# Token sums of a mixture-of-experts layer: one table in memory, or two that are added at the end

## The chip, the cores and the metric

One core of a Trainium2 chip runs the whole kernel in one launch. The metric is device time in microseconds (us), the median of several executions. An engine's instructions run in order; engines and transfers meet at semaphores. The engines are called TensorE (PE), VectorE (DVE), ScalarE (ACT), GpSimd (POOL) and SyncE (SP, which here only issues transfers).

## The reference

One layer of a streaming encoder over 1024 tokens of 1024 float32 values. A block of mixers comes first (it ends in a layer norm whose result is called h1 below), then a mixture-of-experts (MoE) block:

```python
idx, w = route(h1)                  # 6 of 64 experts for each token, and weights
for block of <=128 tokens of one expert e:
    xb  = h1[tok]                                   # gather of rows
    hid = silu(xb @ wg[e]) * (xb @ wu[e])           # 1024 -> 256, twice
    acc = acc.at[tok].add((hid @ wd[e]) * w)        # scatter-add of rows
shared = (silu(h1 @ sg) * (h1 @ su)) @ sd
out = layer_norm(alpha * h1 + acc + shared)         # alpha = 2 ** 0.25
```

A token is in six experts, so six rows are added to its sum, from six different blocks.

## The kernel before

The sums live in a table in memory, `sums` (1024 rows of 1024 float32, 4 KB each). The table is begun with `alpha * h1 + shared` (`begin_sum`, L2253 to L2259; for the last of the eight token tiles with `alpha * h1` alone, whose shared part is added in the finish). h1 itself is stored beside it (`keep_rows`, L2249) as the source of the gathers.

**Expert blocks.** There is a first block for each of the 64 experts (0 to 63), one block ahead for an expert with over 128 tokens (64), and a loop for the rest that runs at least once. Blocks 4 to 59 are a hardware loop over four blocks at a time. For block b:

- SP loads three weight planes of 1 MB (`load_gate_up` L2691 and L2692, `load_down` L2697) into a ring of four slots; the loads for b + 5 and b + 4 go out as blocks b + 1 and b are done with their slots.
- VectorE makes the list of row numbers (L3165 to L3182), the one-hot matrix for a later block (L3160), and turns the gathered rows (`turn_rows`, L3212).
- GpSimd issues four gathers of a quarter row each (`gather_rows`, L3198), for block b + 3, and after them the scatter-add of block b - 1 (`scatter_rows`, L3206).
- TensorE does the up products (L3219, 16 matmuls), the down products of the block before (L3235, 8 matmuls) and two transposes (L3227).
- ScalarE and VectorE scale one half each of the down products into a result tile (`result`, ACT L3040 and DVE L2935). There are two result tiles, so result b first waits until the scatter of b - 2 has landed (`stored[b % 2]`).

The scatter of block b has a wait of its own: that the scatter of b - 1 has landed, since both add into the same table and may hold the same rows:

```python
if has(i, c, -1):
    pool.wait_ge(stored[(c + 1) % 2], 16 * (half(i, c) + c % 2))
```

ScalarE and VectorE run their instructions in a fixed order, so whatever holds a result also holds ScalarE's copy of the turned hidden tile (L3033), VectorE's lists, and behind them `turn_rows` (L3212), on which the next up products wait.

**Finish.** When the last scatter has landed (`ended`), SP issues eight loads of `sums`, one for each token tile (L3278). For tiles 0 to 6 the layer norm starts from the loaded tile; for tile 7 TensorE first adds it to the shared products (L3298 and L3303). Each tile then takes a sum (ACT L3387) and a sum of squares (ACT L3390), two full-width VectorE steps (`gain` L3337 and `bias` L3347, each on 128 x 1024 values with two tensor inputs), some steps on one column (L3326, L3330, L3342, L3364), and a store (L3281). GpSimd has nothing to do there.

## Time and profile before

| | |
|---|---|
| median of 3 executions | 2057.23 us (2054.04 to 2058.53) |
| the profiled execution | 2054.86 us, span 2053.1 us |
| TensorE busy | 1992.9 us, 97% of the span |
| VectorE, GpSimd, ScalarE busy | 55%, 38%, 25% |
| expert blocks, first up product to last down product | 1268.5 to 2012.7 us |
| finish, first load of sums to the end of the span | 2020.2 to 2053.1 us |

The span is the time between the first and the last instruction; the profiled execution's own time is 1.8 us longer. A busy TensorE means that matmuls follow each other; it does not say whether the stage could start the next one sooner. The DMA share is how busy the core's 16 DMA engines were, on average; GB/s is what they moved.

### The profile page before, as it was taken

What the parts mean: (1) busy time and instruction counts of PE and PEld (TensorE: products, weight loads), DVE (VectorE), ACT (ScalarE), POOL (GpSimd) and SP (SyncE); (2) the same over time, 40 slices, a digit from 0 to 9 for tenths busy, and PEclk for the clock granted to TensorE, in tenths of its full rate; (3) what the DMA queues carried; (4) which work ended last, traced back from release to release, by engine and by line L of the source; (5) the groups of instructions that cost most, each with busy time, mean ns of one, the idle gap of its engine ahead of it and who ended that gap; (6) DMA issues with size and microseconds to landing.
All of it is one profiled execution on the core that took longest, in us unless ns stands there. A gap on an engine that the chain in (4) does not pass through costs nothing.

```text
span 2053.1 us, 23779 instructions
## 1 busy us (share of the span) xinstructions
PE 1992.9 (97%) x7241; PEld 1005.4 (49%) x7242; DVE 1134.7 (55%) x3064; ACT 505.2 (25%) x1103; POOL 781.3 (38%) x717
## 2 busy tenths in 40 slices
PE   8999999999999999999999999999999999999994
PEld 6444667575544444444445554444444444444441
DVE  6221546776622222344776757966666666666645
ACT  3111554452312222224331221111111111111114
POOL 1762005622122221215990002654555545454531
PEclk9999999999999999999999999999999999999997
DMA  5421000011132222135257014999999999999964
GB/s 148 125 96 41 21 21 21 22 47 47 41 129 77 77 82 75 49 114 175 96 201 285 31 42 151 361 362 361 354 363 355 369 350 355 350 341 355 339 216 172
DMA packets 129639, 370.45 MB, mean 180 GB/s; under 512 B 33712, under 2 KB 65668, under 8 KB 103832
## 3 DMA queue, kind: packets, MB, share of 16 engines
q1 hardware_dynamic: 103960, 314.83, 41.3%
q0 software_dynamic: 23520, 54.61, 10.5%
q8 instruction: 44, 0.72, 0.1%
q10 hardware_dynamic: 2080, 0.01, 0.1%
q14 instruction: 35, 0.29, 0.0%
HBM read 320.57 MB, written 68.17 MB: 189 GB/s over the span
## 4 chain that ended last, share of the span: by engine, by line
PE 25%; DMA 20%; issue 4%; POOL 3%; DVE 3%; POOLq 0%; ACT 0%; SPq 0%; DVEq 0%
DMA sums<-arena,row_to 19%; PE banks L3219 9%; PE banks L2300 4%; PE banks L3235 4%; PE banks L2347 2%; POOL arena L2136 2%; PE banks L2014 2%; PE banks L279 1%; PE banks L2364 1%; PE banks L2323 1%; DVE arena L3212 1%; DVE index L3182 1%; DMA arena<-in_w_router_dram 0%; DVE arena L3337 0%; PE banks L3227 0%
## 5 line engine op out<-in xcount | busy, mean ns | idle before, releaser
L3219 PE MATMUL banks<-arena 128*128 128x512 f32 x1056 | 467.7, 596 | 3.9 <-issue 3.2
L3198 POOL DMA_INDIRECT arena<-h_rows,index x268 | 282.5, 1054 | 133.4 <-issue 78.8
L3219 PEld LDWEIGHTS banks<-arena 128*128 128x128 f32 x1056 | 197.4, 192 | 228.4 <-issue 228.4
L1720 PE MATMUL banks<-arena 128*128 128x512 f32 x672 | 299.0, 594 | 1.0 <-ACT arena L323 1.0
L3235 PE MATMUL banks<-arena 128*128 128x512 f32 x528 | 237.6, 593 | 1.3 <-ACT arena L3033 0.8
L3206 POOL DMA_INDIRECT sums<-arena,row_to x66 | 109.0, 1652 | 268.4 <-DMA sums<-arena,row_to 229.0
L279 PE MATMUL banks<-arena 128*128 128x512 f32 x416 | 192.1, 599 | 2.2 <-PEq L108 2.2
L1720 PEld LDWEIGHTS banks<-arena 128*128 128x128 f32 x672 | 123.1, 190 | 135.5 <-issue 133.9
L3212 DVE STREAM_TRANSPOSE arena<-arena 128x1024 f32<-128x1024 f32 x66 | 133.7, 2026 | 57.6 <-PE banks L3219 57.5
L3182 DVE TENSOR_SCALAR index<-row 32x1 uint32<-32x1 f32 x1072 | 155.2, 145 | 17.1
L3235 PEld LDWEIGHTS banks<-arena 128*128 128x128 f32 x528 | 100.1, 190 | 126.5 <-issue 124.8
L777 PE MATMUL banks<-arena 128*128 128x512 f32 x336 | 145.0, 593 | 0.2 <-DVE arena L689 0.2
L285 PE MATMUL banks<-arena 128*128 128x256 f32 (+1 forms) x640 | 143.8, 366 | 0.0
L2935 DVE TENSOR_SCALAR arena<-banks,weight 128x512 f32<-128x512 f32 x64 | 48.0, 751 | 160.5 <-DMA sums<-arena,row_to 117.2
L3040 ACT ACTIVATE arena<-banks,weight 128x512 f32<-128x512 f32 x64 | 44.0, 687 | 325.2 <-DMA sums<-arena,row_to 239.1
L2014 PE MATMUL banks<-arena 128*128 128x512 f32 x280 | 120.6, 592 | 0.1
L285 PEld LDWEIGHTS banks<-arena 128*128 128x128 f32 x640 | 105.4, 190 | 19.2 <-issue 10.1
L2300 PE MATMUL banks<-arena 128*128 128x512 f32 x256 | 112.7, 594 | 1.5 <-POOL arena L2136 1.4
L279 PEld LDWEIGHTS banks<-arena 128*128 128x128 f32 x416 | 74.5, 191 | 74.3 <-issue 72.8
L777 PEld LDWEIGHTS banks<-arena 128*128 128x128 f32 x336 | 63.5, 190 | 80.3 <-issue 78.4
L3028 ACT ACTIVATE arena<-banks 128x256 f32<-128x256 f32 x65 | 24.9, 383 | 298.9 <-PE banks L3219 284.0
L2014 PEld LDWEIGHTS banks<-arena 128*128 128x128 f32 x280 | 53.1, 190 | 67.5 <-issue 64.8
(414 smaller groups left out, 2424.0 us busy)
## 6 DMA issues: line engine op xcount, KB each, us to landing
arena<-in_w_exp_gate_dram SPq DMA_DIRECT2D x66, 1024.0 KB, 7.1
arena<-in_w_exp_up_dram SPq DMA_DIRECT2D x66, 1024.0 KB, 10.6
arena<-in_w_exp_down_dram SPq DMA_DIRECT2D x66, 1024.0 KB, 16.4
arena<-in_w_in_dram SPq DMA_DIRECT2D x26, 1024.0 KB, 5.3
gates<-arena SPq DMA_DIRECT2D x60, 256.0 KB, 2.0
arena<-gates SPq DMA_DIRECT2D x15, 1024.0 KB, 7.6
arena<-h_rows,index POOLq DMA_INDIRECT x268
arena<-in_x_dram SPq DMA_DIRECT2D x8, 512.0 KB, 5.8
```

The source lines that it names most:

```text
L279: mm = pe.matmul(bank[0:width], w[:, q, col:col + width], g.hT[:, q, at * HALF:(at + 1) * HALF], start=(q == 0), stop=(q == KT - 1))
L285: mm = pe.matmul(bank[:, m * width:(m + 1) * width], g.hT[:, k, (at + m) * P:(at + m + 1) * P], w[:, k, col:col + width], start=(k == 0), ...
L777: mm = pe.matmul(block_bank(n, b), left[:, k, :], right[:, k, :], start=(alone and k == 0), stop=(k == 3), skip_group_check=True)
L1720: mm = pe.matmul(gate_bank(n, b), left[:, k, :], right[:, k, :], start=(alone and k == 0), stop=(k == 3), skip_group_check=True)
L2014: mm = pe.matmul(product_bank(n, c), lhs[:, k, :], rhs[:, k, :], start=(alone and k == 0), stop=(k == deep[b] - 1), skip_group_check=True)
L2300: mm = pe.matmul(bank[:, mix_bank(m) + h, :], merged[:, k, m * P:(m + 1) * P], wout[k][:, h * HALF:(h + 1) * HALF], start=(k == first), st ...
L3182: ins = dve.tensor_scalar(g.index[32 * b:32 * b + 32, k, q:q + 1], g.row[32 * q:32 * q + 32, k, :], 4.0, float(b), ALU.mult, ALU.add)
L3198: return pool.indirect_dma_start(w.x[k][:, 256 * q:256 * (q + 1)], None, rows, bass.IndirectOffsetOnAxis(ap=g.index[:, k, q:q + 1], axis=0 ...
L3206: return pool.indirect_dma_start(g.sums, bass.IndirectOffsetOnAxis(ap=g.row_to[:, b:b + 1], axis=0), w.y[k], None, bounds_check=last, oob_ ...
L3212: return dve.transpose(w.xT.rearrange("p k (q n) -> p q k n", q=4), w.x[k].rearrange("p (q n k) -> p q k n", q=4, k=KT))
L3219: mm = pe.matmul(g.bank[:, 2, :].rearrange("p (a f) -> p a f", a=2), xT[:, k, :], wgu[:, :, k, :], start=(k == 0), stop=(k == KT - 1))
L3235: mm = pe.matmul(g.bank[:, 4 + h, :], hidT[:, k, :], wdn[:, k, h * HALF:(h + 1) * HALF], start=(k == 0), stop=(k == 1))
```

## The change

There are two tables, `sums0` and `sums1`. Even blocks scatter into the first and odd blocks into the second, so the scatter of b waits for b - 2 and no longer for b - 1. The rest blocks go into the first.

The second table is begun with h1 itself: `keep_rows` stores each tile of h1 twice, into `h1_rows` and into `sums1`. The first is begun with `(alpha - 1) * h1 + shared`. All who waited for the store of h1 now wait for both.

In the finish SP issues sixteen loads, two for each tile, and GpSimd adds the second to the first in place (`tensor_tensor`, 128 x 1024 float32). What waited for the load of a tile now waits for that sum (`both`).

```diff
         def keep_rows(m):
             sp.wait_ge(s["b"], m + 1)
-            sp.dma_start(g.h1_rows[m * P:(m + 1) * P, :], base[:, m, :]).then_inc(h1_stored[m], 16)
+            for rows in (g.h1_rows, g.sums[1]):
+                sp.dma_start(rows[m * P:(m + 1) * P, :], base[:, m, :]).then_inc(h1_stored[m], 16)
...
         def scale(m):
-            act.wait_ge(h1_stored[m], 16)
-            act.activation(base[:, m, :], base[:, m, :], ACT.Copy, scale=ALPHA).then_inc(s["scaled"], 1)
+            act.wait_ge(h1_stored[m], 32)
+            act.activation(base[:, m, :], base[:, m, :], ACT.Copy, scale=ALPHA - 1.0).then_inc(s["scaled"], 1)
...
-                if has(i, c, -1):
-                    pool.wait_ge(stored[(c + 1) % 2], 16 * (half(i, c) + c % 2))
-                else:
+                if has(i, c, -2):
+                    pool.wait_ge(stored[c % 2], 16 * half(i, c))
+                elif not has(i, c, -1):
                     pool.wait_ge(g.sums_begun, 64)
                     pool.wait_ge(g.sums_last, 48)
-                scatter_rows(g, pool, w, c % 2, c % 4).then_inc(stored[c % 2], 16)
+                scatter_rows(g, pool, w, c % 2, c % 4, g.sums[c % 2]).then_inc(stored[c % 2], 16)
...
     def sync(sp):
         sp.wait_ge(ended, 16)
         for m in range(NT):
-            sp.dma_start(z(m), g.sums[m * P:(m + 1) * P, :]).then_inc(sum_in[m], 16)
+            for to, rows in ((z(m), g.sums[0]), (other(m), g.sums[1])):
+                sp.dma_start(to, rows[m * P:(m + 1) * P, :]).then_inc(sum_in[m], 16)
...
         def first_tile():
-            dve.wait_ge(sum_in[0], 32)
+            dve.wait_ge(s["both"], 1)
...
             if m < EARLY:
-                act.wait_ge(sum_in[m], 32)
+                act.wait_ge(s["both"], m + 1)
...
     def gpsimd(pool):
-        pass
+        for m in range(NT):
+            pool.wait_ge(sum_in[m], 48)
+            pool.tensor_tensor(z(m), z(m), other(m), ALU.add).then_inc(s["both"], 1)
```

`sum_base` waits for 32 and scales by `ALPHA - 1.0` in the same way as `scale`, and TensorE's wait before L3298 becomes a wait on `both`.

On SP, where the layer's rows are stored, the program before reads (the last three tiles; `h_rows` here is the table of h1):

```order
L2251 DMA h_rows<-arena 128x1024
L2259 DMA sums<-arena 128x1024
L2251 DMA h_rows<-arena 128x1024
L2259 DMA sums<-arena 128x1024 x4
L2691 DMA arena<-in_w_exp_gate_dram 128x2048
```

and now:

```order
L2252 DMA h_rows<-arena 128x1024
L2252 DMA sums<-arena 128x1024
L2260 DMA sums<-arena 128x1024
L2252 DMA h_rows<-arena 128x1024
L2252 DMA sums<-arena 128x1024
L2260 DMA sums<-arena 128x1024 x4
L2692 DMA arena<-in_w_exp_gate_dram 128x2048
```

One store more stands behind each store of h1, ahead of the begun sums and of the weights of the third expert. No other instruction has moved.

## Rows read from the trace of the kernel before

**Rows 1.** The page, busy time by engine.

```profile
PE 1992.9 (97%) x7241; PEld 1005.4 (49%) x7242; DVE 1134.7 (55%) x3064; ACT 505.2 (25%) x1103; POOL 781.3 (38%) x717
```

**Rows 2.** Timeline, starts of the up products on TensorE (start, us, engine).

```profile
1330.07 7.03 PE L3219 MATMUL banks<-arena 128*128 128x512 f32 x16
...
1644.11 7.03 PE L3219 MATMUL banks<-arena 128*128 128x512 f32 x16
...
1925.51 7.03 PE L3219 MATMUL banks<-arena 128*128 128x512 f32 x16
```

**Rows 3.** Chain that ended last, late in the expert stage (start, us, what).

```profile
1602.90 10.16 DMA sums<-arena,row_to
```

**Rows 4.** Timeline of one block's end, all engines.

```profile
1613.23 0.69 ACT L3040 ACTIVATE arena<-banks,weight 128x512 f32<-128x512 f32 x1 [4.98 <-DMA sums<-arena,row_to]
...
1613.91 1.61 POOL L3206 DMA_INDIRECT sums<-arena,row_to  x1 [4.14 <-DMA sums<-arena,row_to]
```

**Rows 5.** Windows: length, busy by engine, PEclk, DMA share, GB/s.

```profile
1330.07:1644.11 314.04, 314.04 (x988) 144.92 (x987) 210.56 (x725) 38.38 (x86) 165.55 (x142) 1.00 1.01 361
...
1644.11:1925.51 281.40, 275.72 (x853) 127.02 (x852) 179.89 (x625) 33.58 (x75) 142.24 (x125) 1.00 1.00 350
...
2028.00:2032.00 4.00, 0.00 (x0) 0.00 (x0) 3.76 (x7) 3.63 (x9) 0.00 (x0) 0.50 1.01 388
```

**Rows 6.** Timeline, the last expert blocks.

```profile
2012.79 0.75 DVE L2941 TENSOR_SCALAR arena<-banks,weight 128x512 f32<-128x512 f32 x1 [0.63 <-PE banks L3235]
...
2014.76 1.00 POOL L3198 DMA_INDIRECT arena<-h_rows,index  x1 [0.30 <-issue]
...
2016.06 1.61 POOL L3206 DMA_INDIRECT sums<-arena,row_to  x1 [0.30 <-issue]
```

**Rows 7.** Timeline of the finish.

```profile
2020.21 3.69 SPq L3278 DMA_DIRECT2D arena<-sums  x8
...
2023.44 0.69 DVE L3317 BATCH_NORM_STATS2 arena<-arena 128x6 f32<-128x512 f32 x1 [2.66 <-DMA arena<-sums]
...
2031.84 1.28 DVE L3337 SCALAR_TENSOR_TENSOR arena<-arena 128x1024 f32<-128x1024 f32 x1
...
2034.60 3.78 PE L3298 MATMUL banks<-arena,ident 128*128 128x512 f32 x4 [13.32 <-DMA arena<-sums]
...
2034.85 1.28 DVE L3337 SCALAR_TENSOR_TENSOR arena<-arena 128x1024 f32<-128x1024 f32 x1
...
2038.17 3.64 PE L3303 MATMUL banks<-arena 128*128 128x512 f32 x8
...
2043.50 1.00 ACT L3387 ACTIVATE arena<-banks 128x1024 f32<-128x1024 f32 x1
...
2048.72 1.29 DVE L3347 SCALAR_TENSOR_TENSOR arena<-arena 128x1024 f32<-128x1024 f32 x1
```

**Rows 8.** Groups by line (mean ns), then timelines: GpSimd beside VectorE.

```profile
L520 POOL TENSOR_TENSOR arena<-arena 128x1024 f32<-128x1024 f32 x8 | 19.1, 2390 | 0.6
...
197.39 3.78 POOL L1059 TENSOR_TENSOR arena<-arena 128x1024 f32<-128x1024 f32 x2 [5.82 <-POOLq L431]
...
197.40 1.93 DVE L938 COPY arena<-sinks 128x2 f32<-128x2 f32 x1 [3.64 <-PEq L431]
...
201.11 0.15 DVE L938 COPY arena<-sinks 128x2 f32<-128x2 f32 x1
...
310.36 1.23 DVE L1151 TENSOR_TENSOR arena<-arena 128x1024 f32<-128x1024 f32 x1 [0.98 <-ACT arena L1084]
...
318.25 1.91 POOL L1059 TENSOR_TENSOR arena<-arena 128x1024 f32<-128x1024 f32 x1
...
318.92 2.33 DVE L1151 TENSOR_TENSOR arena<-arena 128x1024 f32<-128x1024 f32 x1 [3.15 <-ACT arena L1084]
```

**Rows 9.** Timeline where the layer's rows are stored.

```profile
1226.64 0.32 SPq L2251 DMA_DIRECT2D h_rows<-arena  x1
...
1243.08 1.05 ACT L2586 ACTIVATE arena<-arena 128x1024 f32<-128x1024 f32 x1
```

More of the change, by code:

```diff
@@ L2226, in norm_and_route @@
     g.sums_last = sem("sums_last")
-    g.sums = nc.dram_tensor("sums", [T, D], F32, kind="Internal").ap()
+    g.sums = [nc.dram_tensor(f"sums{i}", [T, D], F32, kind="Internal").ap() for i in range(2)]
     g.sums_begun = sem("sums_begun")
@@ L2258, in begin_sum @@
             done = kept_free if m == 0 else g.sums_last if m in (4, 5, 6) else g.sums_begun
-            sp.dma_start(g.sums[m * P:(m + 1) * P, :], base[:, m, :]).then_inc(done, 16)
+            sp.dma_start(g.sums[0][m * P:(m + 1) * P, :], base[:, m, :]).then_inc(done, 16)
         joint.sync(sp)
@@ L2448, in sum_base @@
             dve.wait_ge(s["dn"], m + 1)
-            dve.wait_ge(h1_stored[m], 16)
-            dve.scalar_tensor_tensor(out=base[:, m, :], in0=base[:, m, :], scalar=ALPHA, in1=flat2(6),
+            dve.wait_ge(h1_stored[m], 32)
+            dve.scalar_tensor_tensor(out=base[:, m, :], in0=base[:, m, :], scalar=ALPHA - 1.0, in1=flat2(6),
                                      op0=ALU.mult, op1=ALU.add).then_inc(s["base"], 1)
@@ L2634, in gpsimd @@
         for m in range(NT):
-            pool.wait_ge(h1_stored[m], 16)
+            pool.wait_ge(h1_stored[m], 32)
         pool.wait_ge(s["clear"], 4)
@@ L3095, in rest_scatter @@
                 pool.wait_ge(v["yb"], n)
-                scatter_rows(g, pool, w, 0, 0).then_inc(done, 16)
+                scatter_rows(g, pool, w, 0, 0, g.sums[0]).then_inc(done, 16)
             def before():
@@ L3200, in gather_rows, with scatter_rows @@
                                    bounds_check=last, oob_is_err=False)
-def scatter_rows(g, pool, w, k, b):
+def scatter_rows(g, pool, w, k, b, sums):
     first, last = w.bounds
     pool.reg_add(last, first, T - 1)
-    return pool.indirect_dma_start(g.sums, bass.IndirectOffsetOnAxis(ap=g.row_to[:, b:b + 1], axis=0), w.y[k], None,
+    return pool.indirect_dma_start(sums, bass.IndirectOffsetOnAxis(ap=g.row_to[:, b:b + 1], axis=0), w.y[k], None,
                                    bounds_check=last, oob_is_err=False, compute_op=ALU.add)
@@ L3264, in finish @@
     scratch = [g.region(RING[1] + D * i, D) for i in range(2)]
-    s = {n: sem("f_" + n) for n in "gu si hid hT hTr dn st ag to sq me ve sd rs xn b2".split()}
+    s = {n: sem("f_" + n) for n in "both gu si hid hT hTr dn st ag to sq me ve sd rs xn b2".split()}
     sum_in = g.rows_in
@@ L3270, in z, with other @@
         return g.region(RING[2] + D * m, D) if m < 6 else g.region(RING[3] + D * (m - 6), D)
+    def other(m):
+        at = RING[1] + D * (m + 2) if m < 4 else RING[3] + D * (m - 1) if m < 7 else TABLES
+        return g.region(at, D)
     def total_of(m):
@@ L3295, in tensor @@
             mm.then_inc(s["hT"], 1)
-            pe.wait_ge(sum_in[m], 32)
+            pe.wait_ge(s["both"], m + 1)
             for h in range(2):
```

## The prediction, made before the changed kernel was run

> **What bounds the kernel now.** I read the page first: TensorE is busy for 97% of the span [rows 1], so only a stage where it could start sooner, or one where it doesn't matter, can give time. Then I read the starts of the up products in the timeline, since one block's start to the next is the block's real price. From 1330.07 to 1644.11 us there are 29 blocks, 10.83 us each and with no gap on TensorE; from there to 1925.51 there are 25, and they take 281.4 us, 11.26 each [rows 2]. So TensorE is the bound for the first half of the expert stage, and something else for the second: 25 x (11.26 - 10.83) = 10.7 us are lost there.
>
> The chain of waits says what. In the second half it is made of one link again and again: a scatter lands 10.16 us after it was issued, GpSimd needs some 0.8 us more to issue the next (1602.90 to 1613.91) [rows 3, 4]. At the same landing ScalarE starts the scaling of a result (1613.23), 4.98 us after it had nothing else to do. That result waits by its text for the scatter two blocks back. It is the same event as GpSimd's wait for "the scatter before", because GpSimd has fallen a whole block behind: its chain takes some 11 us a block and TensorE 10.83. Once that lag is a full block, result b is held, and with it VectorE's lists and row turn, and then the up products.
>
> The third view is the windows. DMA engines show a share of 1.01 and 361 GB/s in the first stretch, 1.00 and 350 GB/s in the second [rows 5]. They have no idle time in either. A block moves 361 x 10.83 = 3.91 MB by the first, 350 x 11.26 = 3.94 MB by the second.
>
> Last comes the finish, 2053.1 - 2020.2 = 32.9 us [rows 7]. Its pace is 3.01 us a tile (gain of one tile at 2031.84, of the next at 2034.85), the back and forth of ScalarE and VectorE. The eight loads are not its pace: the first is used 3.2 us after 2020.2, the last 14.4 us after (tile 7 on TensorE, 2034.60), so a load of 0.5 MB lands every 1.6 us. GpSimd is idle.
>
> **The change part by part.** The sum is made against the profiled execution: span 2053.1, its own time 2054.86, which lies 2.4 us under the median of the runs shown.
>
> 1. *The scatter's wait is gone.* Scatter b still waits for b - 2, but result b did that before it. GpSimd's own work in a block is one scatter (1.61 us) and four gathers of some 1.3 us from start to start, some 7 us [rows 4, 6], so it keeps up with 10.83. Upper bound of the gain: all 10.7 us. Lower bound: nothing. The block asks for 3.94 MB; to do that in 10.83 us needs 364 GB/s, and the engines gave 361 and 350 when they were full [rows 5]. At 361 a block takes 10.91 us and 25 blocks gain 8.6; at 350 they gain nothing, since then the weights are late and take the scatter's place. In the first stretch the same shortage could hide in the ring of four weight slots, which is loaded some three blocks ahead; that reserve isn't endless. I take 4 us, near the middle.
>
> 2. *The last blocks.* The final scatter is issued at 2016.06, right behind the gathers of the loop, which stood behind the scatter before. The result it carries was ready at 2012.79 + 0.75 = 2013.54 [rows 6]. With the chain of scatters gone the gathers are through earlier and only the result is left: gain 2.5 us. It can be no less than nothing and, since the result waits for TensorE, no more than 2.5.
>
> 3. *The second store of h1.* Eight stores of 0.5 MB, and waits that now want both. The last h1 store is issued at 1226.64 and its ScalarE reader runs at 1243.08 [rows 9]; a second transfer of 1.6 us (price as in the finish) hides in those 16 us. Without that cover it would cost its 1.6 us once. I take 0, for the scaling with another constant too.
>
> 4. *The finish: twice the loads.* Sixteen loads at 1.6 us: the pair of tile m is in at 4.8 + 3.2 m, the last at 27.2 us after the first issue.
>
> 5. *The finish: eight adds on GpSimd.* The nearest row is an add of this shape, 2.39 us on average [rows 8]; I use 2.35 for one that nothing holds. It matters more what an add does to VectorE. The same VectorE step took 1.23 us at 310.36 with GpSimd idle and 2.33 us at 318.92, when GpSimd was in an add (318.25 to 320.16): it ends 1.09 us after the add does, as if it had run only then. A copy of two columns took 1.93 us instead of 0.15 beside such an add [rows 8]. So I let an add and a VectorE step with two tensor inputs exclude each other. The adds then alternate with VectorE's steps, 2.35 + 1.28 = 3.63 us, slower than the pairs land (3.2). First add done at 4.8 + 0.1 + 2.35 = 7.3, the second at about 10.5 as its pair allows, the other six 3.63 each: the last at about 32.3.
>
> 6. *What is left behind the last add.* Two paths. Tile 7: TensorE takes 7.2 us (2034.60 to 2041.81), and from ScalarE's sum of tile 7 (2043.50) to the end it is 9.6 us [rows 7]: 32.3 + 0.1 + 7.2 + 9.6 = 49.2. VectorE: the seven gaps between adds let through seven of its steps, and short steps want gaps as well, so it is done with about two tiles and stands at the gain of the third. From the gain at 2031.84 to the end it is 21.3 us [rows 7]: 53.6. Between the two, and nearer the longer since that one is VectorE's own order, I take 52.5: the finish costs 52.5 - 32.9 = 19.6 us more.
>
> The bounds of step 5 and 6: with no exclusion the last add is done at 27.2 + 0.1 + 2.35 = 29.7 and the end is tile 7's path, 29.7 + 0.1 + 7.2 + 9.1 = 46 (the 9.6 less 0.5 of waiting in it), 13 us more than now. If every add waits for a whole tile's steps (2.35 + 2 x 1.28 = 4.9 a tile), the last is done at about 39 and the end is 55 to 56, 23 us more.
>
> Sum: 2053.1 - 4 - 2.5 + 0 + 19.6 = 2066.2 span, 2068 with the 1.8 us around it. The medians stood 2.4 above the profiled time, within a scatter of 4.5 between runs; I add 1: 2069.
>
> *Two rules.* The Trainium skill, page "SBUF — State Buffer", section "SBUF: two separate sides", says that VectorE and GpSimd share one port pair as an exclusive lock, held for a whole instruction, and that a VectorE step with two SBUF inputs is among those that block. The trace agrees in the 2.33 us beside 1.23. It speaks against an add on GpSimd beside this finish; by it the finish costs the 19.6 us, and by shared bandwidth it would be nearer 13. The same skill's page "HBM Reference", section "Specifications (TRN2)", says that a core that streams alone reaches about 425 GB/s. By that, as an estimate, a block's 3.94 MB need 9.3 us and step 1 gains the full 10.7. The trace doesn't agree here: no stretch with a full share goes above 361 over many blocks.
>
> **The rivals.**
>
> - *The weights stay in time.* TensorE runs 10.83 us a block to the end: step 1 gains 10.7. For it: not one of its waits in the trace is for weights, and the second stretch may be slow only because less is asked. Against it: the full DMA share. 2069 - 6.7 = 2062.
> - *The adds don't hold VectorE.* For it: the two prices are single rows, and GpSimd's spans are rough. Against it: a second step, the copy, shows the same. Finish +13: 2069 - 6.6 = 2062.
> - *Not slower: the finish hides most of the adds.* One slice of the finish shows 388 GB/s [rows 5], by which a pair of 1.05 MB takes 2.7 us and not 3.2. Then the last is in at 23.7, and with no hold the end is 23.7 + 2.45 + 7.2 + 9.1 = 42.5, 9.6 more. With steps 1 and 2 as forecast: 2069 - 10 = 2059, within 0.2%. It decides at a finish that costs under 6.5 + 4.1 = 10.6 us.
> - *Worse.* Late weights take the whole of step 1, or adds wait for whole tiles: 2069 + 4 = 2073 or 2069 + 3.4 = 2072; together 2076.
>
> **How the numbers follow.** Chances: the forecast 0.50, weights in time 0.18, no hold 0.11, finish hidden 0.07, worse 0.14. The predicted time is the likeliest, 2069. The range goes from the edge of the two rivals at 2062, less 3 for the spread of runs, to the worse case's 2076 and 1 more: 2059 to 2077. What a measurement of this kernel tells from no change is about 0.2%, 4.1 us, so slower means above 2061.3. The forecast and the worse case are slower, and most of the two rivals at 2062: 0.50 + 0.14 + 0.20 = 0.84. Same: the rest of those and most of the hidden finish, 0.12. Faster: 0.04, if two of the rivals come true together.
>
> **What the changed profile would show.** Step 1: no chain of scatters behind 1644 us, GpSimd's waits at the scatter ended by results and no longer by DMA, and blocks under 11.2 us; if up products or SP's weights end the waits there, the shortage is real, and if 10.83 holds to 1925 us, it wasn't. Step 2: the last scatter right behind its result. Step 3: nothing moved before 1260 us. Steps 4 to 6: sixteen loads, the last pair some 27 us after the first issue, adds 3.6 us apart, VectorE's steps at 2.5 us and more while adds run, the end 50 to 54 us after the first load. The prediction is wrong if the finish costs under 13 or over 23 us, or if the expert stage gains more than 11 us or loses.

## The result and the profile after

The changed kernel takes 2071.36 us (median of 4 runs, 2070.97 to 2072.74), the kernel before 2057.6 in the same comparison. The ratio is 1.0068, with a 95% interval of 1.0052 to 1.0084: slower by 0.7%. The profiled execution has a span of 2069.7 us where before's was 2053.1, so 16.6 us have to be accounted for. The medians differ by less, 13.8 us, because before's profiled execution was a quick one: 2054.86 us against a median of 2057.6.

The page of the changed kernel, busy time by engine and then the chain that ended last, by engine and by line (answers to [rows 1]):

```profile
PE 1991.2 (96%) x7241; PEld 1003.5 (48%) x7242; DVE 1150.0 (56%) x3064; ACT 505.8 (24%) x1103; POOL 817.4 (39%) x725
...
PE 34%; DMA 12%; POOL 3%; DVE 3%; issue 2%; SPq 0%; ACT 0%; DVEq 0%; POOLq 0%
PE banks L3220 15%; DMA arena<-in_w_exp_up_dram 11%; PE banks L3236 7%; PE banks L2301 4%; PE banks L2348 2%; POOL arena L2136 2%; PE banks L2014 2%; PE banks L279 1%; PE banks L2365 1%; DVE arena L3343 1%; PE banks L2324 1%; PE banks L3228 1%; DMA arena<-in_w_router_dram 0%; DVE arena L3213 0%; PE banks L2311 0%
```

TensorE has the same work. The scatters, which held 19% of the old chain, have left it, and a load of expert weights stands in their place with 11%. (Lines behind 2250 are one higher than before, those of the finish six.)

**The expert stage.** The timeline of the changed kernel, starts of up products on TensorE (answers to [rows 2]). The last is the rest block, which began at 1999.95 before:

```profile
1330.58 7.03 PE L3220 MATMUL banks<-arena 128*128 128x512 f32 x16
...
1557.99 7.03 PE L3220 MATMUL banks<-arena 128*128 128x512 f32 x16
...
1569.65 7.11 PE L3220 MATMUL banks<-arena 128*128 128x512 f32 x16 [0.67 <-issue]
...
1647.91 7.03 PE L3220 MATMUL banks<-arena 128*128 128x512 f32 x16
...
1865.71 7.03 PE L3220 MATMUL banks<-arena 128*128 128x512 f32 x16
...
1930.69 7.03 PE L3220 MATMUL banks<-arena 128*128 128x512 f32 x16
...
2001.77 7.13 PE L3220 MATMUL banks<-arena 128*128 128x512 f32 x16 [0.68 <-DVE arena L3213]
```

Of these, 1647.91 answers to 1644.11 and 1930.69 to 1925.51. Blocks are 10.83 us apart until 1557.99. The next is 11.66 us later, and from 1557.99 to 1865.71 there are 27 blocks at 11.40 us. So the lost time starts eight blocks earlier than before. From 1330 us to the block of 1925.51 the changed kernel needs 600.1 us where the old one needed 595.4; it then wins 3.4 of that back up to the rest block. From the same block at 1330 us to the rest block it is 671.2 us against 669.9. The stage, which was to give 4 us, costs 1.3 in these two profiles.

The same two windows as in [rows 5], then the groups by line in the second of them (busy, mean ns of one, idle time before them and what ended it), then one piece of the chain that ended last:

```profile
1330.07:1644.11 314.04, 311.83 (x971) 143.85 (x972) 209.01 (x724) 38.42 (x86) 172.71 (x146) 1.00 1.00 358
1644.11:1925.51 281.40, 274.11 (x849) 125.82 (x848) 182.18 (x625) 33.66 (x75) 148.15 (x125) 0.99 0.99 349
```

```profile
L3220 PE MATMUL banks<-arena 128*128 128x512 f32 x397 | 177.5, 600 | 7.3 <-DMA arena<-in_w_exp_up_dram 4.9 <-issue 2.1
...
L3207 POOL DMA_INDIRECT sums<-arena,row_to x25 | 40.3, 1611 | 74.5 <-DVE weight L2919 66.8 <-issue 7.7
```

```profile
1637.70 33.80 DMA arena<-in_w_exp_up_dram
```

GpSimd at the scatter no longer waits for DMA at all: the step before it is done, then the row list of the result. The change did what it says. But the up products now wait for their weights (the load above lands 33.8 us after its issue; from 1644 to 1925 us such loads are 60% of the chain that ended last, where scatters were 96% before), and the DMA engines move 358 and 349 GB/s where they moved 361 and 350. The wait has changed its name and kept its size.

**The last blocks** (timeline; answers to [rows 6]): the last result, the last scatter, the first load of the finish.

```profile
2014.62 0.75 DVE L2942 TENSOR_SCALAR arena<-banks,weight 128x512 f32<-128x512 f32 x1 [4.72 <-PE banks L3236]
...
2016.23 1.61 POOL L3207 DMA_INDIRECT sums<-arena,row_to  x1 [4.55 <-DVE arena L2942]
...
2021.05 8.57 SPq L3284 DMA_DIRECT2D arena<-sums  x16
```

The scatter waits for nothing but its result, 0.86 us behind its end (before: 2.5 us). From the rest block's up product to the first load it is 19.3 us against 20.3.

**The finish** (timeline; answers to [rows 7]): the eight adds, VectorE's gain (L3343) and bias (L3353), tile 7 on TensorE, ScalarE's sum of tile 7, VectorE's last step.

```profile
2026.01 2.34 POOL L3403 TENSOR_TENSOR arena<-arena 128x1024 f32<-128x1024 f32 x1 [8.16 <-DMA arena<-sums]
...
2030.13 2.88 DVE L3343 SCALAR_TENSOR_TENSOR arena<-arena 128x1024 f32<-128x1024 f32 x1
...
2032.15 19.50 POOL L3403 TENSOR_TENSOR arena<-arena 128x1024 f32<-128x1024 f32 x6 [0.22 <-DMA arena<-sums]
...
2036.22 3.36 DVE L3343 SCALAR_TENSOR_TENSOR arena<-arena 128x1024 f32<-128x1024 f32 x1
...
2040.12 2.76 DVE L3353 SCALAR_TENSOR_TENSOR arena<-arena 128x1024 f32<-128x1024 f32 x1
...
2049.37 3.35 DVE L3343 SCALAR_TENSOR_TENSOR arena<-arena 128x1024 f32<-128x1024 f32 x1
...
2051.70 3.78 PE L3304 MATMUL banks<-arena,ident 128*128 128x512 f32 x4 [28.59 <-POOL arena L3403]
...
2053.26 1.28 DVE L3353 SCALAR_TENSOR_TENSOR arena<-arena 128x1024 f32<-128x1024 f32 x1
...
2055.28 3.79 PE L3309 MATMUL banks<-arena 128*128 128x512 f32 x8
...
2060.10 1.00 ACT L3393 ACTIVATE arena<-banks 128x1024 f32<-128x1024 f32 x1
...
2065.32 1.28 DVE L3353 SCALAR_TENSOR_TENSOR arena<-arena 128x1024 f32<-128x1024 f32 x1
```

The last six adds take 19.50 us, 3.25 each. While they run, VectorE's gain takes 3.36 us and its bias 2.76; two us later, with GpSimd done, the bias takes 1.28 again. The last add ends at 2051.65, 30.6 us after the first load. The finish is 2069.7 - 2021.05 = 48.6 us, 15.8 more than before.

The account, in spans: 0.5 us ahead of 1330 us, 1.3 in the stage, -1.0 between the rest block and the first load, 15.8 in the finish: 16.6.

### The profile page after: what moved, and what is told of

Read it like the earlier page. It is cut to its first block, busy times and chain, and to the rows that moved or that the text cites. A ratio compares the mean times of both kernels' runs of the same rounds, so it can differ in the third digit from the quotient of the medians.

```text
span 2069.7 us, 23802 instructions
## 1 busy us (share of the span) xinstructions
PE 1991.2 (96%) x7241; PEld 1003.5 (48%) x7242; DVE 1150.0 (56%) x3064; ACT 505.8 (24%) x1103; POOL 817.4 (39%) x725
## 4 chain that ended last, share of the span: by engine, by line
PE 34%; DMA 12%; POOL 3%; DVE 3%; issue 2%; SPq 0%; ACT 0%; DVEq 0%; POOLq 0%
PE banks L3220 15%; DMA arena<-in_w_exp_up_dram 11%; PE banks L3236 7%; PE banks L2301 4%; PE banks L2348 2%; POOL arena L2136 2%; PE banks L2014 2%; PE banks L279 1%; PE banks L2365 1%; DVE arena L3343 1%; PE banks L2324 1%; PE banks L3228 1%; DMA arena<-in_w_router_dram 0%; DVE arena L3213 0%; PE banks L2311 0%
## 5 line engine op out<-in xcount | busy, mean ns | idle before, releaser
L3220 PE MATMUL banks<-arena 128*128 128x512 f32 x1056 | 468.8, 597 | 11.2 <-DMA arena<-in_w_exp_up_dram 6.0
L3199 POOL DMA_INDIRECT arena<-h_rows,index x268 | 295.0, 1101 | 204.3 <-DVE index L3183 141.4
L3207 POOL DMA_INDIRECT sums<-arena,row_to x66 | 108.3, 1640 | 185.4 <-DVE weight L2919 149.5
L285 PEld LDWEIGHTS banks<-arena 128*128 128x128 f32 x640 | 105.4, 190 | 19.2 <-issue 10.1
## 6 DMA issues: line engine op xcount, KB each, us to landing
arena<-sums SPq DMA_DIRECT2D x16, 512.0 KB, 10.4
```

The costliest lines, as they stand in the source:

```text
L285: mm = pe.matmul(bank[:, m * width:(m + 1) * width], g.hT[:, k, (at + m) * P:(at + m + 1) * P], w[:, k, col:col + width], start=(k == 0), ...
L3199: return pool.indirect_dma_start(w.x[k][:, 256 * q:256 * (q + 1)], None, rows, bass.IndirectOffsetOnAxis(ap=g.index[:, k, q:q + 1], axis=0 ...
L3207: return pool.indirect_dma_start(sums, bass.IndirectOffsetOnAxis(ap=g.row_to[:, b:b + 1], axis=0), w.y[k], None, bounds_check=last, oob_is ...
L3220: mm = pe.matmul(g.bank[:, 2, :].rearrange("p (a f) -> p a f", a=2), xT[:, k, :], wgu[:, :, k, :], start=(k == 0), stop=(k == KT - 1))
```

## The experiments

Two theories went into them. The first: in the expert stage the DMA engines are full, so taking a wait away only uncovers the next one; and the finish pays for its loads, for the adds, and for VectorE being kept out during the adds. The rivals: scatters that overlap cost the stage something of their own; the chain of scatters is a bound of its own, whatever the traffic; the finish is long only because of its loads, or only because each tile waits for its add. A "stage" below is the time between the first up product and that of the rest block: 731.5 us before, 732.8 after. Each ratio is to the kernel before, on the same chip; that kernel's median was 2057.4 to 2057.9 each time, so that medians of different rounds can be compared.

### The old wait, with two tables

```
-                if has(i, c, -2):
-                    pool.wait_ge(stored[c % 2], 16 * half(i, c))
-                elif not has(i, c, -1):
+                if has(i, c, -1):
+                    pool.wait_ge(stored[(c + 1) % 2], 16 * (half(i, c) + c % 2))
+                else:
```

> The two tables, loads and adds of the changed kernel stay; only the wait of scatter b for scatter b - 1 is put back, as before the change. First theory (in the expert stage the DMA engines are the bound, so a result held by a scatter and a late weight cost the same): nothing is gained or lost by the wait, so the time is that of the changed kernel within 3 us, 2068 to 2073, with the finish again at 48.6 us from the first load. Second theory (scatters that overlap cost the DMA engines more, which is why the changed kernel reaches up product 59 at 1930.7 and the old one at 1925.5): the old stage comes back and the time falls by 2 to 5 us, 2066 to 2069, with up product 59 at about 1926. Third theory (the removed wait did gain 4 to 10 us, and something else in the changed stage lost them): 2075 to 2081.

2074.42 us, ratio 1.0080 (1.0066 to 1.0093); the interval overlaps that of the changed kernel. The waits at the scatter are back (line L3207, what ended the idle time before it, us and times):

```profile
  DMA sums<-arena,row_to: 227.2, 53
```

The stage is 733.2 us, 0.4 from the changed kernel's: over the whole stage, the wait that the change removes is worth nothing that can be measured. Between the rest block and the first load it is worth 20.3 - 19.3 = 1.0 us, the whole of what the last blocks gained. The finish is 48.3 us. The medians differ by 3.1 us. In the profiled executions the largest part of the difference lies ahead of the stage, where the two kernels are the same (the first up product starts 3.0 us later). The first theory's figure was 2068 to 2073, so the total missed it by 1.4; the second theory's stage did not come, up product 59 is at 1932.1 and not at 1926 (660.2 us after the first up product, where the changed kernel has 661.7 and the kernel before 657.0).

### The stage alone: one table left out of the finish

```
-            for to, rows in ((z(m), g.sums[0]), (other(m), g.sums[1])):
-                sp.dma_start(to, rows[m * P:(m + 1) * P, :]).then_inc(sum_in[m], 16)
+            sp.dma_start(z(m), g.sums[0][m * P:(m + 1) * P, :]).then_inc(sum_in[m], 16)
...
-            pool.tensor_tensor(z(m), z(m), other(m), ALU.add).then_inc(s["both"], 1)
```

> The changed kernel with the finish of before: eight loads, of the first table alone, and no adds. It leaves the second table, with h1 and the odd experts' rows, out of the output; its loads and adds are the only work that is left out. It shows what the stage alone brings. First theory (the stage gains nothing, it is bound by the DMA engines): first load at about 2021, finish 32.9 us, span 2054, so 2056 to 2059, within 0.2% of before. Second theory (the gain of 4 us and 2.5 us that was forecast is there and hidden by something in the finish): 2049 to 2053. Third theory (the stage lost 5 us for good): 2061 to 2064.

2056.73 us, ratio 0.9994 (0.9985 to 1.0003): no difference to before. Stage 731.8 us, finish 32.9 us, as before to the tenth. So the whole cost of the change lies in the finish. The interval leaves at most 3.1 us of gain for everything ahead of it, and the last blocks alone gave 1.0.

### The loads without the adds, and the adds without the wait

```
-            dve.wait_ge(s["both"], 1)
+            dve.wait_ge(sum_in[0], 48)
...
-            pool.tensor_tensor(z(m), z(m), other(m), ALU.add).then_inc(s["both"], 1)
```

> The changed kernel with all sixteen loads, each tile waiting for both of its loads, but without the eight adds on GpSimd; the second table is left out of the output. First theory (the adds hold VectorE and set the pace of the finish): the loads alone cost less than half. At the 410 GB/s that the changed kernel's finish showed, the last pair is in 25 us after the first load, TensorE needs 7.2 us for tile 7 and 9.1 us follow: 41 to 42 us of finish, 7 less than with adds, so 2063 to 2066. Second theory (the loads are nearly all of the cost, the adds only hide in their shadow): 46 to 48 us of finish, 2068 to 2071.

The second kernel of the pair has the same waits, and GpSimd works beside them:

```
-            pool.tensor_tensor(z(m), z(m), other(m), ALU.add).then_inc(s["both"], 1)
+            pool.tensor_tensor(other(m), other(m), other(m), ALU.add).then_inc(s["both"], 1)
```

> As the kernel with all loads and no waited adds, but GpSimd does eight adds of the same shape into the second table's own tiles, and no engine waits for them; the second table is left out of the output. First theory (an add keeps VectorE out for its whole time): though no tile waits for an add, VectorE's tiles are still about 6.5 us apart while the adds run, and the finish stays at 46 to 49 us, 2068 to 2072. Second theory (the finish is long because each tile waits for its add): VectorE's steps take 1.3 us and the finish is that of the kernel without adds, 41 to 42 us, 2063 to 2066.

2063.41 us (ratio 1.0030, 1.0020 to 1.0041) and 2068.88 us (1.0055, 1.0041 to 1.0068). The finishes are 41.0 us and 44.5 us. Timeline of the kernel with loads alone:

```profile
2018.23 8.67 SPq L3284 DMA_DIRECT2D arena<-sums  x16
...
2041.43 3.51 PE L3304 MATMUL banks<-arena,ident 128*128 128x512 f32 x4 [21.14 <-DMA arena<-sums]
...
2042.78 1.28 DVE L3353 SCALAR_TENSOR_TENSOR arena<-arena 128x1024 f32<-128x1024 f32 x1 [4.76 <-DMA out_dram<-arena]
```

The last pair is in 23.2 us after the first load. The end, however, is set by something that the expectation did not have, though its 41 to 42 us came true: VectorE stands still for 4.76 us because an output tile that it wants to write again has not left yet. The stores of the output queue behind the loads: the time from issue to landing of an output store there (answer for the tile `out_dram`) is

```profile
DMA to landing us min/median/max: 2.6/2.6/12.3
```

The changed kernel doesn't have this wait; its tiles follow each other more slowly.

Timeline of VectorE in the kernel with adds that nobody waits for:

```profile
2036.68 2.91 DVE L3343 SCALAR_TENSOR_TENSOR arena<-arena 128x1024 f32<-128x1024 f32 x1
...
2040.12 2.30 DVE L3353 SCALAR_TENSOR_TENSOR arena<-arena 128x1024 f32<-128x1024 f32 x1
```

No step here depends on an add, and yet gain and bias take 2.91 and 2.30 us instead of 1.28. That is the hold by itself: 44.5 - 41.0 = 3.5 us of the finish. It is a little under what the changed kernel has, since these adds read the same tile twice and took 1.89 us alone instead of 2.34. The expectation, 46 to 49 us, was too high; the mechanism holds. The remaining 48.6 - 44.5 = 4.1 us is the wait for the adds, with what is left of the hold in it. Taken in this order, the 15.8 us are 8.1 for the loads, 3.5 or more for the hold and the rest for the wait. The parts are not independent: the 8.1 include the 4.76 us at the output tile, which the two kernels with adds do not have.

### The adds on VectorE

```
+        def both(m):
+            dve.wait_ge(sum_in[m], 48)
+            dve.tensor_tensor(z(m), z(m), other(m), ALU.add).then_inc(s["both"], 1)
...
+            if m < NT - 1:
+                both(m + 1)
             middle(m)
             bias(m - 1)
...
     def gpsimd(pool):
+        pass
```

> The changed kernel with its eight adds moved from GpSimd to VectorE, the add of tile m + 1 in front of the bias of tile m - 1. First theory (GpSimd's adds cost the finish twice: their own 2.34 us and the time for which VectorE stands still): VectorE's adds take 1.2 to 1.3 us, its steps 1.28, so a tile takes about 4.3 us, and the finish 44 to 46 us instead of 48.6; 2066 to 2069. Second theory (the hold is not the point, eight adds more in VectorE's row cost more than they save): the finish takes 48 us or more, 2071 or over.

2070.72 us, ratio 1.0066 (1.0052 to 1.0080): the same as with GpSimd's adds, and a finish of 49.4 us. The finish is the second theory's (48 us or more; its time, 2071 or over, was missed by 0.3), the first missed it by 3 us. The timeline:

```profile
2026.19 1.22 DVE L3322 TENSOR_TENSOR arena<-arena 128x1024 f32<-128x1024 f32 x1 [3.12 <-DMA arena<-sums]
...
2046.45 1.28 DVE L3358 SCALAR_TENSOR_TENSOR arena<-arena 128x1024 f32<-128x1024 f32 x1 [1.65 <-DMA out_dram<-arena]
...
2054.03 3.78 PE L3304 MATMUL banks<-arena,ident 128*128 128x512 f32 x4 [30.45 <-DVE arena L3322]
```

The prices are as expected or lower: adds 1.22 us, steps 1.28, and 3.85 us a tile, where 4.3 was expected, while GpSimd is idle. What I had left out is where tile 7's add stands in VectorE's order: behind six tiles. It is done when TensorE can start at 2054.03, later than with GpSimd (2051.70), and VectorE is idle for most of the 7.9 us that TensorE then takes. The output store costs 1.65 us more. The order of the work takes back what the cheaper add gives.

### Less traffic: the changed kernel and the kernel before

```
-                load_down(g, sp, val(i, c) + 4, c)
+                if c < 3:
+                    load_down(g, sp, val(i, c) + 4, c)
...
-                pe.wait_ge(g.exp_down_in[c % 4], (quarter(i, c) + 1) * 16)
+                pe.wait_ge(g.exp_down_in[c % 4], (quarter(i, c) + 1) * 16 if c % 4 < 3 else 16)
```

> The changed kernel, but the down weights of the fourth ring slot are loaded once and kept, so that every fourth expert works with another expert's down weights: 1.05 MB less in every four blocks, 6 to 7% of the stage's traffic, and nothing else changed. First theory (the DMA engines are the bound of the changed stage): the weights stay in time, up products 10.83 us apart until 1910 us, up product 59 at 1915 to 1917 and a total of 2055 to 2060. Second theory (something else, such as scatters or GpSimd, sets the 11.4 us): at most 3 us gained, 2068 to 2072.

> The kernel before with the same 6 to 7% less traffic (the down weights of the fourth ring slot loaded once). First theory (the chain of scatters is slow because the DMA engines are full: 10.2 us to land): with less traffic the scatters land earlier, GpSimd doesn't fall behind, 10.83 us a block to the end, 2044 to 2049; the changed kernel with the same lighter traffic is 12 to 15 us slower, which is its finish. Second theory (the chain is a bound of its own): blocks stay above 11.1 us in the second half, 2053 to 2057, and the changed kernel with lighter traffic is only 3 to 7 us slower than this one.

2055.26 us (ratio 0.9988, 0.9979 to 0.9997) and 2041.10 us (0.9923, 0.9910 to 0.9937). With 6 to 7% fewer bytes each kernel is 16 us faster. Both stages run at 10.83 us a block to the block that began at 1925.51 before, and take 717.4 and 717.8 us. The window from 1644 to 1925 us of the changed kernel with less traffic, with TensorE busy throughout:

```profile
1644.11:1925.51 281.40, 281.40 (x885) 129.79 (x884) 189.23 (x651) 35.01 (x78) 155.15 (x130) 1.00 0.98 337
```

And the groups by line of the kernel before with less traffic in the same stretch:

```profile
L3220 PE MATMUL banks<-arena 128*128 128x512 f32 x416 | 182.8, 592 | 0.0
...
L3207 POOL DMA_INDIRECT sums<-arena,row_to x26 | 45.8, 1760 | 97.6 <-DMA sums<-arena,row_to 75.6 <-DVE index L3183 15.6 <-issue 6.5
```

2041.1 us is 3 us under the range of the first theory; the difference between the two light kernels is inside it.

In the changed kernel the small relief removes every wait for weights: bytes were what it lacked. In the old kernel TensorE doesn't wait at all any more, though the chain of scatters is still there and GpSimd still waits 75.6 us for landings. So the chain has no fixed price of its own. But the lighter traffic doesn't speed up each link either, as the expectation had it. Two scatters that follow each other on GpSimd, in the kernel before with less traffic (timeline), then the window from the one to the other and the window from the scatter ahead of them (1713.89) to the first:

```profile
1724.83 1.61 POOL L3207 DMA_INDIRECT sums<-arena,row_to  x1 [4.07 <-DMA sums<-arena,row_to]
1732.69 1.61 POOL L3207 DMA_INDIRECT sums<-arena,row_to  x1 [0.98 <-issue]
```

```profile
1724.83:1732.69 7.86, 7.86 (x28) 3.67 (x27) 4.73 (x15) 1.34 (x3) 5.66 (x6) 1.00 0.91 280
1713.89:1724.83 10.94, 10.94 (x35) 5.00 (x34) 7.28 (x25) 1.34 (x3) 5.65 (x6) 1.00 1.01 360
```

From 1644 to 1925 us one scatter in four, the one behind a block that loads no down weights, is followed by the next after 7.9 to 10.4 us; in the window shown the DMA share falls to 0.91 there. The other three are still 10.9 to 12.3 us apart, as before the relief or slower. The chain catches up once in four blocks, and that is enough for a mean of 10.83. So the pace of the chain depends on what is being loaded beside each scatter.

And with the stage out of the way the two medians differ by 14.2 us, about the difference of their finishes, 48.5 - 33.3 = 15.2. From the rest block to the first load both take 19.2 us: without its lag the old chain costs nothing there either.

### Four result tiles, one table

```
-    w.y = [g.region(HT0 + D * i, D) for i in range(2)]
+    w.y = [g.region(at, D) for at in (HT0, HT0 + D, BASE + 4 * D, TABLES)]
...
-                if has(i, c, -2):
-                    act.wait_ge(stored[c % 2], half(i, c) * 16)
+                if has(i, c, -3):
+                    act.wait_ge(stored[(c + 1) % 2], (half(i, c) + c % 2) * 16 - 16)
```

> The kernel before, one table and one chain of scatters, but with four result tiles instead of two, and a result that waits for the scatter three back instead of two. It takes away only the hold of results by the chain's lag. First theory (DMA engines full: taking any wait away only makes the weights late): up product 59 within 3 us of before's 1925.5, 2055 to 2060, no difference to before that can be measured. Second theory (held results were the loss, and two tables had a cost of their own in the stage): faster by 4 to 10 us, 2047 to 2053.

2061.88 us, ratio 1.0024 (1.0015 to 1.0033), so neither figure: a little slower than before. The waits from 1644 to 1925 us show why (groups by line):

```profile
L3220 DVE STREAM_TRANSPOSE arena<-arena 128x1024 f32<-128x1024 f32 x24 | 48.7, 2029 | 90.2 <-DMA arena<-h_rows,index 90.2
L3214 POOL DMA_INDIRECT sums<-arena,row_to x25 | 44.3, 1771 | 110.5 <-DMA sums<-arena,row_to 91.7 <-issue 10.5 <-DVE index L3190 8.3
```

No result is held any more. Instead VectorE's row turn waits for gathers, 90.2 us: they stand in GpSimd's row behind the scatter that waits for the scatter before. The edit took away the waits of ScalarE and VectorE for the chain and not the chain, and scatters on their way to landing are still 86.5% of the chain that ended last in this window. So this run shows that more result tiles don't help while each scatter waits for the one before; it says nothing on what happens when the chain is gone. Its stage is 738.6 us, 7.2 longer than before's, 4.6 of them up to block 59 (661.6 us) and 2.6 after it. Why it is longer and not the same isn't shown.

### The last norm's rows loaded late

```
-            for dst, src in zip(scale_rows(g), (g.ins["ln2_g"][0], g.ins["ln2_b"][0])):
-                sp.dma_start(dst, src.rearrange("(a n) -> a n", a=1).to_broadcast([P, D])).then_inc(g.gb_in, 16)
             sp.wait_ge(s["up"], 1)
...
+            for dst, src in zip(scale_rows(g), (g.ins["ln2_g"][0], g.ins["ln2_b"][0])):
+                sp.dma_start(dst, src.rearrange("(a n) -> a n", a=1).to_broadcast([P, D])).then_inc(g.gb_in, 16)
             last.sync(sp)
```

> The kernel before, one table; only the two loads of the last norm's gain and bias, spread to 128 partitions (1.05 MB together), are issued at about 1976 us instead of 1293 us, that is after the stretch in which the DMA engines are full. First theory (the stage is bound by bytes: a block's 3.94 MB take 11.26 us): 1.05 MB less in that stretch are worth up to 3 us; up product 59 at 1922 to 1924, 2054 to 2056. Second theory (not bound by bytes, but by the chain of scatters alone): no difference, 2057 to 2058.

> The changed kernel with the same two loads moved to about 1976 us. First theory (bound by bytes in the changed stage as well): up to 3 us less than the changed kernel's 2071.4, 2067 to 2070. Second theory: no difference, 2071 to 2072.

On the kernel before: 2057.92 us, ratio 1.0000 (0.9991 to 1.0009). On the changed kernel: 2066.62 us, 1.0041 (1.0028 to 1.0055), where it had 1.0068 (1.0052 to 1.0084). The same 1.05 MB less in the full stretch are worth nothing in the one and, by the medians, 4.7 us in the other. In the changed kernel's profile 3.5 us of it are between the first up product and that of block 59 (658.2 us instead of 661.7). I had expected up to 3 us in both. The starts of the up products show where it comes from (timeline of the changed kernel with late rows):

```profile
1654.31 7.03 PE L3220 MATMUL banks<-arena 128*128 128x512 f32 x16
1666.87 7.13 PE L3220 MATMUL banks<-arena 128*128 128x512 f32 x16 [1.56 <-DMA arena<-in_w_exp_up_dram]
```

Blocks are 10.83 us apart until 1654.31, which is 386 us behind the first up product. In the six kernels with two tables, the new wait and full traffic the first longer block comes after 289 to 311 us, in both kernels with late rows after 386 or 387. So the changed kernel is bound by a backlog of weight loads, and 1.05 MB less ahead of it let the ring hold out for seven to nine blocks more. The old kernel gains nothing, which fits the run with less traffic: the pace of its chain depends on what is loaded beside each scatter and not on how many bytes are behind. The two intervals of the changed kernel overlap slightly, so the 4.7 us is less sure than the zero; the stage agrees with it, 729.5 us (and 728.4 in the last version below) against 731.3 to 733.8 in the six.

### The cheapest two tables

```
-        for m in range(NT):
+        for m in (0, 1, 7, 2, 3, 4, 5, 6):
             for to, rows in ((z(m), g.sums[0]), (other(m), g.sums[1])):
...
+                for i2, rows in enumerate((z(m), other(m))):
+                    pe.matmul(bank[:, sum_bank[m] + h, :], g.ident[:], rows[:, h * HALF:(h + 1) * HALF],
+                              start=(i2 == 0), stop=False)
```

With this, four output tiles instead of three, and the adds of tiles 0 to 6 on VectorE:

> Two tables with the cheapest finish that the runs so far point to: adds of tiles 0 to 6 on VectorE, both tables of tile 7 summed by TensorE into its bank, tile 7's pair loaded third, four tiles for the output instead of three. First theory (what is left of the finish is VectorE's row: 8.9 us to the first gain and 3.85 us a tile): a finish of 40 to 43 us, 2063 to 2066, still slower than before by 0.25 to 0.4%, since the stage gives nothing back. Second theory (the stage does give something, and the finish hid it): 2060 or less.

2065.83 us, ratio 1.0040 (1.0026 to 1.0053). Its timeline, TensorE's sum of tile 7 and the add of tile 2, which now waits for its loads:

```profile
2030.91 6.60 PE L3305 MATMUL banks<-arena,ident 128*128 128x512 f32 x8 [8.36 <-DMA arena<-sums]
...
2033.46 1.23 DVE L3323 TENSOR_TENSOR arena<-arena 128x1024 f32<-128x1024 f32 x1 [2.68 <-DMA arena<-sums]
```

The time is inside the first theory's range; the finish, 43.5 us, is 0.5 over it. It is 5.1 less than the changed kernel's, and still 10.6 over before's. The last version has this finish and the late rows, both edits as above:

> Two tables with both repairs: the cheapest finish (adds on VectorE, tile 7 on TensorE, four output tiles; 2065.8 alone) and the last norm's gain and bias loaded at about 1976 us (2066.6 alone, 4.8 under the changed kernel). First theory (the two sit in different stretches and add up): 2071.4 - 5.6 - 4.8 = 2061, 2059 to 2063, up product 59 at about 657 to 659 us behind up product 0, finish 43 to 44 us; still not faster than before. Second theory (the gain of the late rows was only a lucky place of the runs): 2064 to 2067, as without it.

2063.89 us, ratio 1.0027 (1.0018 to 1.0036): 7.5 us better than the changed kernel and slower than before. That is 0.9 over the first theory's range and 0.1 under the second's, so the time alone doesn't decide between them. The block 59 figure is 656.9 us and the finish 43.5, both as the first theory had them. With both repairs two tables still lose, because the stage has nothing to give and the loads alone cost 8 us. No version that adds up both tables beats the kernel before; the only ones that do move fewer bytes in the stage, and they work with wrong down weights.

## Why the prediction was right, and where it was off

The time, 2071.4, is inside the range and 2.4 from the 2069 forecast; the side, slower, is that of the 0.84. But that it came out so near is luck: the terms of the sum were off by more than the sum, in both directions. In spans: 2066.2 forecast, 2069.7 measured, a difference of 3.5 = 5.3 (step 1) + 1.5 (step 2) + 0.5 (step 3) - 3.8 (steps 4 to 6). Of the signs that the prediction named, those of the stage and of the end were missed: blocks were to stay under 11.2 us and took 11.4, the end was to come 50 to 54 us after the first load and came after 48.6, and it was to be called wrong if the stage loses, which it did by 1.3 us in the profiles. This loss alone is not clear of the scatter: the stage is 731.3 to 733.8 us in the six profiles with two tables, the new wait and full traffic, and 731.5 and 735.0 in the two with one table and two result tiles. That the 4 us are absent is clear, by the run with one table left out.

- **Step 1** is the one that failed. It said "I take 4 us, near the middle"; it was a loss of 1.3. The two ends follow from their rates, 8.6 us at 361 GB/s and nothing at 350, and it named weights that "are late and take the scatter's place". The middle between two mechanisms is no mechanism, though: the windows showed full DMA engines in both stretches, and the lower end was the reading that this supports. The changed kernel moved 349 GB/s there and waited for weights, and the run with less traffic took these waits away. The reserve of the ring, which the prediction called not endless, ran out at 1558 us, eight blocks before the old kernel's chain became the bound; I had no row for how fast it is used up and placed it beyond the first stretch.
- **Step 2**: 2.5 forecast, 1.0 measured, and 1.0 again in the run that puts the wait back. The last scatter went out 0.86 us behind its result and not at once, and I had not allowed for the landing: 4.8 us from scatter to first load instead of 4.2.
- **Step 3**: nothing forecast, 0.5 us by 1330 us, which is inside what profiles of the same front differ by (up product 0 is between 1267.7 and 1271.9 in all of them).
- **Step 4**: the last pair, forecast at 27.2 us, was in after 23.2 in the kernel with loads alone. The loads ran at up to 420 GB/s, which is 1.25 us for 0.52 MB, and not at the 1.6 us that I took from the spacing before; the rival that named 388 GB/s was nearer. The 420 stands in a window of the changed kernel's finish:

```profile
2032.00:2036.00 4.00, 0.00 (x0) 0.00 (x0) 2.47 (x4) 3.97 (x8) 3.85 (x2) 0.50 1.03 420
```

- **Step 5** held in kind: first add done at 7.3 us, as forecast; adds of 2.34 us; VectorE kept out, shown by the run in which nothing waits for an add. They follow each other at 3.25 us instead of 3.63, so the last was done at 30.6 and not 32.3. 3.25 is less than 2.34 + 1.28, so an add and a step don't exclude each other for all of the time that their rows show.
- **Step 6** was right in kind and 2.2 us too large: 20.2 us behind the last add forecast, 18.0 measured; the rest of the 3.8 is the earlier last add. I let VectorE be "done with about two tiles" when the last add ends and stand at the gain of the third. It stood at the gain of the fourth (2049.37), since each tile took 6.57 us under the adds, and a tile afterwards is 3.01. The remainder, 17 us from the end of the hold, is VectorE's row as forecast: tile 7 was off TensorE at 2059.1 and ScalarE's sum of it came at 2060.10, in its turn behind tile 6.

Of the two rules, the one from the Trainium skill, "SBUF — State Buffer", section "SBUF: two separate sides", on the lock between VectorE and GpSimd, was to give 19.6 us against nearer 13 without it; the finish cost 15.8, and the trace agrees with the lock itself: 2.91 and 2.30 us for steps of 1.28 that depend on no add. The sum by the rule was too high for the count of tiles and for the 3.63 us of a full exclusion, not for the lock being absent. The other, from the Trainium skill, "HBM Reference", section "Specifications (TRN2)", about 425 GB/s for a core that streams alone, agrees with the 420 GB/s of plain loads in the finish and not with the stage, where 349 to 361 were all that gathers, accumulating scatters and weights got together.

The rivals: *weights stay in time* is out by the changed trace, and came true only in the run with 6 to 7% fewer bytes. *The adds don't hold VectorE* is out. *The finish hides most of the adds* is out at 15.8 us, though the loads alone (8.1) were under its mark of 10.6. Of *worse*, the first half, "late weights take the whole of step 1", is what happened; the smaller finish kept the total near the forecast.

The changed kernel lost 4.7 us up to block 59 and then won 3.4 back up to the rest block. The second half of that has a cause. These are the two up products that follow block 59 (1925.51 and 1930.69), before and then after (timelines):

```profile
1939.49 8.69 PE L3219 MATMUL banks<-arena 128*128 128x512 f32 x16 [2.21 <-issue]
1951.98 7.03 PE L3219 MATMUL banks<-arena 128*128 128x512 f32 x16
```

```profile
1942.91 7.10 PE L3220 MATMUL banks<-arena 128*128 128x512 f32 x16 [1.24 <-issue]
1953.81 7.03 PE L3220 MATMUL banks<-arena 128*128 128x512 f32 x16
```

Two blocks take 26.5 us before and 23.1 after, and that is the 3.4. It recurs: from block 59 to the rest block every kernel with two tables and the new wait takes 71.1 to 71.7 us, the one with the old wait 73.0, one table 74.4 and 74.7, and one table with less traffic, where the chain has no lag, 71.2. So the removed wait does give something, nearly 2 us by the run that puts it back, but only there, where the old chain's lag was paid. The first half stays open: up to block 59 the six kernels with two tables, the new wait and full traffic take 659.6 to 662.6 us, those with one table and two result tiles 657.0 and 660.3, and one profile of each can't tell a cause from the spread.

## What to carry to other kernels

When all DMA engines are full over a stretch, a wait for a DMA there can be a name for the shortage and not its cause. Here the chain of scatters was removed and late weights took its place at the same pace. Test it with a run that moves a few per cent less; here 6 to 7% gave 16 us in both kernels. Then look block by block at where the relief acts, since a mean hides it. Fewer bytes are not shown to be the only remedy. From 1644 to 1925 us of the kernel before the DMA queues show (packets, MB, share of the 16 engines; the first are SyncE's transfers, the second GpSimd's gathers and scatters):

```profile
q1 hardware_dynamic: 10859, 79.08, 72.3%
q0 software_dynamic: 8403, 19.44, 27.8%
```

By these rows a byte of a gather or scatter takes 1.6 times the engines' time of a byte of weights, and no run here tried to make those cheaper. Check also that an edit removes the chain itself: four result tiles removed only the wait of two engines for it. And price what a split buffer costs where it is joined: twice the loads, an add for each tile, where the add stands in its engine's order, and what it keeps out.

## What was not expected of the hardware

- The mean DMA share hardly tells a bound from a near miss: 0.98 with no wait of TensorE in 281 us, 0.99 and 1.00 with 11.3 us a block instead of 10.83. In the kernel before with less traffic, windows from one scatter to the next showed more: 1.01 in a full block, 0.91 behind the block without down weights.
- 6 to 7% fewer bytes did not bring the scatters of the chain closer together on the whole: three gaps in four stayed at 10.9 to 12.3 us, and only the fourth fell to 7.9 to 10.4.
- Output stores behind sixteen loads took up to 12.3 us to land instead of 2.6 and stopped VectorE for 4.76 us, in the version whose tiles wait for no add. With eight loads the wait never showed.
- With loads alone sixteen were in 23.2 us after the first issue, where the eighth of eight was used at 14.4 us: twice the bytes in 1.6 times the time.
- A GpSimd add that reads one tile twice took 1.89 us alone and one that reads two tiles 2.34, and VectorE's gains beside them took 2.91 and 3.36 us: the add and the held step both grow by 0.45.
